# A hybrid encoder layer on one core: on-chip routing list, clearing moved into attention, rounded kv products and a moved transpose

### Which function is being tuned?

```python
h = rms_norm(x, norm_mix_w)
proj = h @ w_in            # q,k,v,z of the DeltaNet group, 16 gate columns, q,k,v of attention
...
q_b = apply_rope(rms_norm(q_b, q_norm_w), cos, sin); k_b = apply_rope(rms_norm(k_b, k_norm_w), cos, sin)
o_b = bidir_gqa_blocks(q_b, k_b, v_b)
x = x + concat(o_a, o_b) @ w_out
# experts: top-1 group of 4, then top-2 of its 8 experts, tokens laid out in blocks of 128 per expert
dest = pad_start[e_sorted] + (arange(n_assign) - count_start[e_sorted])
x_buf = zeros(n_blocks * 128, D).at[dest].set(xf[tok_sorted])
y_buf[b] = (silu(xb @ w_gate[e]) * (xb @ w_up[e])) @ w_down[e]    # for each block b
out = zeros(T, D).at[tok_sorted].add(y_buf[dest] * gate)
return rms_norm(x + out, final_norm_w)
```

### What was edited?

- Token projections: z's and q's weights are loaded, rounded and subtracted in four pieces each; kv's weights are rounded and subtracted on GpSimd, and kv is made of three fp32r products per slice of 128 channels instead of one f32 product; the next tile is turned between z and q instead of between q and kv.
- Attention: its load queue also writes zeros to blocks 32 to 63 of the expert result, two blocks a tile of queries; the clearing at the start of the expert stage is gone.
- Routing: the list of token numbers by slot is made on the chip: VectorE splits each slot number into block and row, marks both by comparison (the block's mark is multiplied by the token number), TensorE adds up 32 f32 products, and VectorE casts the sum into a 128 x 64 tile. The clearing of the list in memory, the scatter and the list's DMA reads in the expert stage are gone; each block's numbers come by a copy on GpSimd.

```diff
@@ -223,9 +229,11 @@
                 sp.dma_start(nw[:, :], dr["norm_mix_w"].rearrange("(k p) -> p k", p=P),
                              allow_slow_non_contiguous=True).then_inc(consts_in, 16)
 
-                sp.dma_start(w_zq[:, :, Z0:Q0], w[:, :, C_Z:C_GATES]).then_inc(z_weights_in, 16)
+                for c in range(CHUNKS):
+                    sp.dma_start(w_zq[:, some(c), Z0:Q0], w[:, some(c), C_Z:C_GATES]).then_inc(zq_in[0][c], 16)
                 load(0, 1)
-                sp.dma_start(w_zq[:, :, Q0:K0], w[:, :, C_ATT:C_ATT + GDN_W]).then_inc(q_weights_in, 16)
+                for c in range(CHUNKS):
+                    sp.dma_start(w_zq[:, some(c), Q0:K0], w[:, some(c), C_ATT:C_ATT + GDN_W]).then_inc(zq_in[1][c], 16)
                 sp.dma_start(w_kv[:, :, 0:NK - 16], w[:, :, C_ATT + GDN_W:D_IN]).then_inc(weights_in, 16)
                 sp.dma_start(w_kv[:, :, NK - 16:NK], w[:, :, C_GATES:C_ATT],
                              allow_slow_non_contiguous=True).then_inc(weights_in, 16)
...
@@ -240,6 +248,10 @@
 
             @block.gpsimd
             def _(pool):
+                pool.wait_ge(weights_in, 32)
+                pool.tensor_copy(kv_first[:, :, :], w_kv[:, :, :]).then_inc(kv_rounded, 1)
+                pool.wait_ge(kv_rounded, 1)
+                pool.tensor_tensor(kv_rest[:, :, :], w_kv[:, :, :], kv_first[:, :, :].bitcast(F32), ALU.subtract).then_inc(kv_ready, 1)
                 with pool.Fori(0, TILES // 2) as i:
                     for j in range(2):
                         t = i * 2 + j
...
@@ -295,9 +307,12 @@
                     act.activation(qs[:, j, 1, :], qs[:, j, 0, :], ACT.Sqrt, bias=eps[:, 0:1], scale=1.0 / ATT_D).then_inc(qk_rms[j], 1)
 
                 row_stats(0, 0)
-                round_weights(0)
+                for c in range(CHUNKS - 1):
+                    round_weights(0, c)
                 round_xT(0, 0)
-                round_weights(1)
+                round_weights(0, CHUNKS - 1)
+                for c in range(CHUNKS):
+                    round_weights(1, c)
                 rounds(act, None, tile)
 
             @block.vector
...
@@ -306,23 +321,27 @@
                 dve.memset(eps[:, :], EPS).then_inc(eps_set, 1)
                 dve.wait_ge(consts_in, 32)
 
-                def normalize(i, j):
+                def normalize(i, j, first=False):
                     dve.wait_ge(*row_rms.now(i, j))
                     own.link(dve.reciprocal(stat[:, j, 2:3], stat[:, j, 1:2]))
                     dve.wait_ge(*transposed.before_last(i, j))
                     dve.tensor_scalar(xn[:, j, :], x_in[:, j, :], stat[:, j, 2:3], None, ALU.mult).then_inc(normed[j], 1)
+                    if first:
+                        rest_of_weights(0, 0)
                     dve.wait_ge(*transposed.now(i, j))
                     dve.wait_ge(*projected.before_last(i, j))
                     dve.wait_ge(*stored_xT.before_last(i, j))
                     dve.tensor_tensor(xT[:, j, :, :], tp[:, :, :], nw[:, :].unsqueeze(2).broadcast_to([P, KD, P]),
                                       ALU.mult).then_inc(xT_ready[j], 1)
+                    if first:
+                        rest_of_weights(0, 1)
                     dve.wait_ge(*xT_rounded.now(i, j))
                     dve.tensor_tensor(xT_rest[:, j, :, :], xT[:, j, :, :], xT_first[:, j, :, :].bitcast(F32), ALU.subtract).then_inc(parts_ready[j], 1)
...
@@ -351,9 +370,11 @@
                     own.mark(dve.tensor_tensor(out[:, :, :, 0], rot[:, 0], rot[:, 1], ALU.subtract))
                     dve.tensor_tensor(out[:, :, :, 1], rot[:, 2], rot[:, 3], ALU.add).then_inc(roped[j], 1)
 
-                normalize(0, 0)
-                for n in range(2):
-                    rest_of_weights(n)
+                normalize(0, 0, True)
+                for c in range(2, CHUNKS):
+                    rest_of_weights(0, c)
+                for c in range(CHUNKS):
+                    rest_of_weights(1, c)
                 dve.wait_ge(rope_in, 16 * (2 + NH))
                 rounds(dve, own, tile)
...
@@ -371,19 +392,20 @@
                 def tile(i, j, last=False):
                     pe.wait_ge(*parts_ready.now(i, j))
                     for n, out in enumerate((pz, pq)):
-                        pe.wait_ge(w_ready, n + 1)
-
                         pe.wait_ge(*(taken if n else z_ready).last(i, j))
                         for k in range(KD):
+                            if k % KC == 0:
+                                pe.wait_ge(w_ready, n * CHUNKS + k // KC + 1)
                             for x, w in ((xT_first, w_first), (xT_first, w_rest), (xT_rest, w_first)):
                                 ins = pe.matmul(out[:, :], x[:, j, k, :], w[:, k, n * GDN_W:(n + 1) * GDN_W],
                                                 start=k == 0 and x is xT_first and w is w_first, stop=k == KD - 1 and x is xT_rest)
                         ins.then_inc(projected[j], 1)
-                    if not last:
-                        transposes(*following(i, j))
-                    pe.wait_ge(weights_in, 32)
+                        if n == 0 and not last:
+                            transposes(*following(i, j))
+                    pe.wait_ge(kv_ready, 1)
                     for k in range(KD):
-                        ins = pe.matmul(pk[:, :], xT[:, j, k, :], w_kv[:, k, :], start=k == 0, stop=k == KD - 1)
+                        for x, w in ((xT_first, kv_first), (xT_first, kv_rest), (xT_rest, kv_first)):
+                            ins = pe.matmul(pk[:, :], x[:, j, k, :], w[:, k, :], start=k == 0 and x is xT_first and w is kv_first, stop=k == KD - 1 and x is xT_rest)
                     ins.then_inc(projected[j], 1)
 
...
@@ -1389,11 +1413,17 @@
                     if un.has(-2):
                         store(un.ahead(-2))
 
+
+                    sp.dma_start(dr["y"].rearrange("(t a p) w -> t p a w", p=P, a=2)[bass.ds(i * 2 + (j + N_BLOCKS // 4), 1)].rearrange("o p a w -> (o p) a w"),
+                                 zeros[:, :].unsqueeze(1).broadcast_to([P, 2, D_MODEL])).then_inc(zeroed, 16)
+
+                sp.wait_ge(zeros_set, 1)
                 over_tiles(sp, tile)
                 store(END)
                 for j in range(2):
                     sp.wait_ge(stored[j], 16 * (TILES // 2))
                 sp.wait_ge(w_out_in, 16)
+                sp.wait_ge(zeroed, 16 * (N_BLOCKS // 4))
 
             @block.tensor
             def _(pe):
...
@@ -1966,7 +2000,23 @@
                 for k in range(TOP_K):
                     link(tt(OH[k][:, :, :], OH[k][:, :, :], pos[:, :, :], ALU.mult))
                     link(dve.tensor_reduce(col[:, k, :], OH[k][:, :, :], AX.X, ALU.add))
-                dve.tensor_copy(dest[:, :, :], col[:, 0:TOP_K, :]).then_inc(marks["dest"], 1)
+                link(dve.tensor_copy(dest[:, :, :], col[:, 0:TOP_K, :]))
+
+                flat = lambda x: x.rearrange("p k t -> p (k t)")
+                link(ts(slot_int[:, 0, :], flat(dest[:, :, :]), 7, None, ALU.logical_shift_right))
+                own.mark(ts(slot_int[:, 1, :], flat(dest[:, :, :]), P - 1, None, ALU.bitwise_and))
+                own.wait()
+                link(dve.tensor_copy(slot_part[:, :, :], slot_int[:, :, :]))
+                marked = in_block[:, :, :, :].rearrange("p k t b -> p (k t) b")
+                link(tt(marked, slot_part[:, 0, :].unsqueeze(2).broadcast_to([P, ROWS, N_BLOCKS]),
+                        iota[:, 0:N_BLOCKS].unsqueeze(1).broadcast_to([P, ROWS, N_BLOCKS]), ALU.is_equal))
+                for k in range(TOP_K):
+                    own.mark(tt(in_block[:, k, :, :], in_block[:, k, :, :], along(tokens[:, :], N_BLOCKS), ALU.mult))
+                own.wait()
+                for k in range(TOP_K):
+                    half = slice(k * TILES, (k + 1) * TILES)
+                    tt(in_row[:, half, :], slot_part[:, 1, half].unsqueeze(2).broadcast_to([P, TILES, P]),
+                       iota[:, :].unsqueeze(1).broadcast_to([P, TILES, P]), ALU.is_equal).then_inc(marks["rows"], 1)
 
                 link(tt(cmp[:, :, :], incl[0:1, :].unsqueeze(1).broadcast_to([1, N_BLOCKS, N]),
                         iota[0:1, 0:N_BLOCKS].unsqueeze(2).broadcast_to([1, N_BLOCKS, N]), ALU.is_le))
@@ -1997,8 +2047,9 @@
                 link(dve.tensor_copy(eb[:, 0:2], ebi[:, 0, 0:2]))
                 link(ts(eb[:, 0:2], eb[:, 0:2], 16.0, None, ALU.mult))
                 link(ts(eb[:, 2:3], incl[0:1, N - 1:N], -1.0, None, ALU.add))
-                link(ts(eb[:, 3:4], incl[0:1, N - 1:N], -16.0, 16.0 * N_BLOCKS, ALU.mult, ALU.add))
-                link(dve.tensor_copy(table[:, BT_STORES, 0:4], eb[:, 0:4]))
+                link(dve.tensor_copy(table[:, BT_STORES, 0:3], eb[:, 0:3]))
+                dve.wait_ge(placed, 1)
+                link(dve.tensor_copy(slot_tokens[:, :], by_slot[:, :]))
 
             @block.scalar
             def _(act):
@@ -2015,21 +2066,12 @@
```

(100 more changed lines are left out.)

### Where does the old version spend its time?

One profiled execution on the slowest core, in us unless ns is written; L12 is line 12 of the kernel. 1 busy time (PEld: TensorE's weight loads), 2 busy tenths in 40 slices (PEclk: granted clock), 3 DMA queues, 4 the chain that ended last, 5 costly groups with the idle time before them and its releaser, 6 DMA issues. The chain is left out here.

```text
span 3415.2 us, 51270 instructions
## 1 busy us (share of the span) xinstructions
PE 3044.1 (89%) x16920; PEld 2485.0 (73%) x16920; DVE 2378.4 (70%) x2856; ACT 1908.9 (56%) x2444; POOL 535.2 (16%) x582
## 2 busy tenths in 40 slices
PE   7996999579999997999999998899089999999990
PEld 5774887479999896677777776788078888888870
DVE  4554665455555554888888886554379999999977
ACT  4443554233334443688788787222078878888862
POOL 0110000065554551000000000000310111111103
PEclk9998999789999998999999999899599999999995
DMA  4334112221122212000000000654277799977957
GB/s 147 107 107 144 50 62 92 71 81 62 61 64 81 69 62 90 27 18 16 18 18 18 12 12 16 209 184 148 102 259 266 268 351 397 361 250 289 363 188 307
DMA packets 278483, 465.37 MB, mean 136 GB/s; under 512 B 57205, under 2 KB 131957, under 8 KB 277386
## 3 DMA queue, kind: packets, MB, share of 16 engines
q1 hardware_dynamic: 252186, 378.91, 31.9%
q0 software_dynamic: 19456, 60.87, 5.0%
q10 hardware_dynamic: 6768, 24.64, 1.8%
HBM read 357.40 MB, written 107.00 MB: 136 GB/s over the span
## 5 line engine op out<-in xcount | busy, mean ns | idle before, releaser
L1510 DVE TENSOR_TENSOR probs_rest<-probs,probs_first 128x1024 fp32r<-128x1024 f32 x256 | 313.4, 1224 | 83.7 <-ACT probs_first L1566 82.8
L1560 ACT ACTIVATE probs<-scores_by_key 128x1024 f32<-128x1024 f32 x256 | 262.8, 1027 | 139.8 <-PE scores_by_key L1411 139.8
L1496 DVE TENSOR_REDUCE row_max<-scores_by_query 128x1 f32<-128x1024 f32 x251 | 306.3, 1220 | 24.5 <-PE scores_by_query L1423 23.4
L1566 ACT ACTIVATE probs_first<-probs 128x1024 fp32r<-128x1024 f32 x256 | 271.5, 1060 | 8.1
L2287 DVE TENSOR_TENSOR w_piece_rest<-w_up_slots,w_piece_first 128x2048 fp32r<-128x2048 f32 x94 | 215.5, 2293 | 51.9 <-ACT w_piece_first L2208 51.9
L2208 ACT ACTIVATE w_piece_first<-w_gate_slots 128x2048 fp32r x94 | 180.9, 1924 | 123.7 <-issue 71.5
L2287 DVE TENSOR_TENSOR w_piece_rest<-w_down_slots,w_piece_first 128x2048 fp32r<-128x2048 f32 x94 | 215.1, 2289 | 20.6 <-ACT w_piece_first L2208 19.1
L2287 DVE TENSOR_TENSOR w_piece_rest<-w_gate_slots,w_piece_first 128x2048 fp32r<-128x2048 f32 x94 | 215.5, 2293 | 17.7 <-ACT w_piece_first L2208 15.0
L1433 PE MATMUL pv<-probs_first,v_first 128*65 128x512 f32 x512 | 205.6, 402 | 0.7 <-DVE probs_rest L1510 0.7
L2028 POOL DMA_INDIRECT scratch_slot_token<-token_ids,dest x32 | 32.3, 1009 | 1094.6 <-DVE dest L1969 1082.9
L1435 PE MATMUL pv<-probs_rest,v_first 128*65 128x512 f32 x512 | 202.2, 395 | 0.0
(11 more groups left out here) (463 smaller groups left out, 8062.0 us busy)
## 6 DMA issues: line engine op xcount, KB each, us to landing
w_gate_slots<-in_w_gate SPq DMA_DIRECT2D x32, 2048.0 KB, 12.9
w_up_slots<-in_w_up SPq DMA_DIRECT2D x32, 2048.0 KB, 15.9
w_down_slots<-in_w_down SPq DMA_DIRECT2D x32, 2048.0 KB, 9.7
scratch_y<-y_block ACTq DMA_DIRECT2D x47, 512.0 KB, 6.3
scratch_y<-zeros_g SPq DMA_DIRECT2D x17, 512.0 KB
x_in<-in_x SPq DMA_DIRECT2D x16, 512.0 KB, 4.0
scratch_xT<-xT_tile POOLq DMA_DIRECT2D x16, 512.0 KB, 4.4
scratch_feat<-features SPq DMA_DIRECT2D x8, 1024.0 KB, 4.2
```

What stands on the lines that cost most here:

```text
L1496: dve.tensor_reduce(peak[:, un.g, x // 2, x % 2:x % 2 + 1], flat(sweep_place(x % room)[:, :, :]), AX.X, ALU.max).then_inc(peaked.sem, 1)
L1510: dve.tensor_tensor(at_slot(p_rest), at_slot(prob), at_slot(p_first).bitcast(F32), ALU.subtract).then_inc(rest_ready.sem, 1)
L1560: act.activation(pair_of(prob[:, s % P_RING, :, :]), pair_of(st[:, s % S_RING, :, :]), ACT.Exp, scale=SCALE).then_inc(exped.sem, 1)
L1566: act.activation(pair_of(p_first[:, s % P_RING, :, :]), pair_of(prob[:, s % P_RING, :, :]), ACT.Copy).then_inc(first_ready.sem, 1)
```

### What were the times without the change?

| what | value |
|---|---|
| time, median of 3 | 3420.51 us (3419.77 to 3421.53) |
| profiled execution: time, span | 3416.79 us, 3415.2 us |
| PE, PEld | 3044.1 us (89%), 2485.0 us (73%) |
| DVE, ACT, POOL | 2378.4 us (70%), 1908.9 us (56%), 535.2 us (16%) |
| mean granted TensorE clock | 0.948 |

### What was predicted before the run?

TensorE was taken to pace token projection at 16.3 us a tile. Token projections +32 us (+27 steady tiles, +6 first, 1 back in the last) and routing with experts -29 summed to +3: 3423 us, range 3404 to 3441.

### Faster or slower?

About level: a run takes 0.22% more time than it did.

| | before | changed |
|---|---|---|
| time, median of 7 | 3419.89 us (3418.55 to 3423.25) | 3428.49 us (3424.58 to 3433.77) |
| ratio, 95% interval | | 1.0022 (1.0013 to 1.0032) |
| profiled execution: time, span | 3416.79 us, 3415.2 us | 3428.89 us, 3427.2 us |
| mean granted TensorE clock | 0.948 | 0.945 |

A forecast was written before the change was run, and what follows sets the result against it.

The forecast's parts named there:

- The wait for xn: Steady token-projection tiles: TensorE stalls 2.9 us for xn before the moved transposes; net +1.9 us a tile, +27 us over 14.
- Its way to a faster kernel: Token projections: VectorE's rope work slides so xn meets z's end, stall under 1 us a tile, 3396 us; faster had chance 0.30.
- The clock behind the wait: Token projections: a low clock after a long idle adds 1 us to q in the first tile; none named for steady tiles.
- kv in rounded products: Token projections: 24 rounded products of 272 columns take 3.0 us, where kv took 4.1 us until the next z.
- The first tile: Token projections: q now follows xn, which waits behind the rope constants: +6 us, however early split weights let z start.
- Routing and ids: Routing to experts: expert stage starts about 24 us sooner, ids save 2.9, no clearing perhaps 2.5: -29 us.
- TensorE's 32 small products: Routing: they run near 2443 to 2446 us, with VectorE's table work before them ending near 2442.
- the missing clearing among the first blocks: Start of the expert stage: without the clearing, its first blocks perhaps save 2.5 us.
- Clearing under attention: Attention stage: writing the zeros there is hidden, with no time added.

### Why was the prediction right in direction and short in one term?

The main cause of the measured outcome: turning the next tile between z and q makes TensorE wait 3.1 us per tile for the normalized tile xn, and in 11 of 14 tiles it then runs at half the clock for a while. That lengthens the token projections by 51.9 us (the end of the last kv product moved from 288.3 to 340.2 us) and outweighs the 29.1 us that the routing list on chip saves and 10.5 us in the feature stage. With the turning put back behind q and all else as changed the kernel took 3378.8 us instead of 3428.5, and the granted clock of the 14 steady tiles was 1.00 instead of 0.93.

**The wait for xn: right.** The prediction read it from the order of VectorE's work: while TensorE makes z of one tile, VectorE still ropes the tile before and only then normalizes the tile behind, which is ready 8.8 us after z's first product started, while z takes 5.8. It forecast 2.9 us of wait; the trace has 3.08 to 3.10 in all 14. Its way to a faster kernel, a wait under 1 us and 3396 us, did not come. Net of the faster kv it forecast 1.9 us a tile; the tiles in which the clock stayed high, and all tiles of the kernel with the wait filled by twelve spare products, last 18.4 us against 16.3, which is 2.1.

**The clock behind the wait: the step that failed.** The prediction gave the low clock 1 us in the first tile and nothing in the 14 steady ones. Behind the same wait of 3.1 us the granted clock fell to 1.2 GHz in 11 tiles (products 0.43 us apart) and stayed at 2.4 GHz in 3 (0.23 us apart), each fourth tile. That cost 17.1 us: filling the wait with spare products, with the turning left where it is, moved the end of the stage from 340.2 to 323.1 us, and every tile took 18.4 us. Why each fourth tile is spared was not tested. The prediction had itself priced a low clock behind the long idle of the first tile; the step that failed is that it gave the short waits none. The Trainium skill (TensorE: Matmul & The Clock Gate, section "What's actually happening") calls the throttled state the default, which activity releases, with 1.2 and 2.4 GHz as its two levels; the trace agrees, the pitch being 0.43 or 0.23 us with little between. The Trainium skill (TensorE: Matmul & The Clock Gate, section "Wait — 56ns, not 53.3ns?") gives 426.7 ns from start to start for 512 columns at the low level, as measured here, and 215.7 ns at the high one, where this trace has 233 ns for rounded fp32 products; for this kernel the 233 ns count.

**kv in rounded products: right in size.** 24 products of 272 columns took 3.0 us as forecast by scaling from 512 columns, instead of 3.8 us and a wait of 0.26. What the prediction didn't say is that this gain can't be had with the turning after q: the next z then waits 0.9 us for the rest part of the turned tile, and the tile stays at 16.3 us, in the kernel with the rounded kv alone too. In the middle of q the turning meets xn 0.3 us after it is wanted and is early enough for that chain: 15.6 us a tile, 3373.2 us in all.

**The first tile: right.** Forecast +6 us, measured +5.3. Split weights let z start 7.6 us sooner, but VectorE waits for the rope constants before it makes the second tile's xn, which is ready at 39.7 us, and q now stands behind it. With z's and q's weights loaded in pieces as the only change, the time was the same (ratio 0.9999, 0.9987 to 1.0011).

**Routing and ids: right, from slightly other parts.** Forecast -29 us, measured -29.1 from the slot numbers to the experts' first product. The prediction put TensorE's 32 small products behind VectorE's table, in 3 us, and the list 24.7 us behind the slot numbers; they began while VectorE was still marking rows, took 13.9 us and ended 2.2 us behind the table, and the list was made 22 us behind the slot numbers. The prediction's own times for the list, 2468.6 and 2446, are 22.6 us apart, though it wrote 24. Of the forecast, 2.5 us were to come from the missing clearing among the first blocks; from the experts' first product to the end the kernel didn't change (931.2 and 931.4 us), so that part was nothing, and the list and its ids gave that much more: the first gather came 24.3 us behind the slot numbers instead of 53.9. Clearing under attention cost nothing that the traces show. With the old token projections and the new list the kernel was 25 to 43 us faster than before.

**The feature stage: not forecast.** It took 309.6 us from its first product to the weights of its last three, instead of 320.1, with no line of it changed. All five kernels with rounded kv products have 308 to 310 us (one profile each), the two with the old token stage, or with only its weights split, and the old routing have 320 and 321, and the one with the old token stage and the new routing 314. In the shorter ones the weight blocks land sooner after their issue (median 6.6 us against 7.6), and TensorE waits less at the turning of features (0.8 to 1.1 us at a time against 2.0 to 2.4) and its clock stays at 1.00 in the second half of the stage instead of 0.97. The shorter stage goes with the kv part in every profile, but the last kernel, at 314, is 5.7 us shorter with no change ahead of the stage, so the cause is not shown: what makes those loads faster stays open.

**The sum.** Forecast +32 in the token projections, -29 behind them, 3423 us. Measured +51.9, -29.1 and -10.5. The clock's 17 us and the feature stage's 10 were both missed and partly cancelled, so it was in part luck that 3428.5 us lay within the range of 3404 to 3441. The direction is no strong evidence either: the forecast of 3423 us was close to no change, and the chances for faster, same and slower stood at 0.30, 0.34 and 0.36.

### What carries over to other kernels?

Before a step that another engine must prepare is moved forward in TensorE's program, look where that engine's own program puts the preparation: here it stood behind 6.7 us of work on the tile before, and the best of three places was neither between z and q (20.0 us a tile) nor after q (16.3), but where the one chain has just ended and the next still fits, in the middle of q (15.6). A wait of 3 us on TensorE must be priced with what the clock does behind it: 3.1 us of waiting cost 4.7 in 11 tiles of 14. And a faster group of products gives nothing while the next group waits for something else.

### What did the runs show of the hardware?

- The same wait of 3.1 us, with the same work before and behind it, let the clock fall in 11 tiles and not in 3, the 4th, 8th and 12th; twelve spare products in the wait kept it up in all 14, and the kernel with more work on TensorE was 14 us faster (3414.1 us against 3428.5).
- The feature stage, with unchanged instructions, ran 10 to 12 us faster in the kernels with rounded kv products in the stage ahead, with the same loads landing 1 us sooner (median 6.6 us against 7.6); it ran 5.7 us faster in one kernel in which only later stages had changed.
- GpSimd rounded 128x2176 numbers in 2.0 us and subtracted them in 4.8 us; VectorE takes 2.29 us for a subtraction of 128x2048.
